# One residual product of the second tile in the place of three products on ones

**Profile.** How to read it: one execution, slowest core, us unless ns; L and a number is a source line. 1 busy time by engine, 2 the same in 40 slices (tenths; PEclk the granted TensorE clock), 3 DMA queues, 4 the chain that set the end, 5 groups by cost and what they waited for, 6 DMA issues and landing times.

```text
span 733.2 us, 9071 instructions
## 1 busy us (share of the span) xinstructions
PE 706.7 (96%) x3414; PEld 368.0 (50%) x3414; DVE 222.9 (30%) x783; ACT 144.1 (20%) x389; POOL 22.1 (3%) x44
## 2 busy tenths in 40 slices
PE   8999999999999998999999999999999999998995
PEld 7885646433333333335788966647433333333331
DVE  0155656312102111205001288666312101210205
ACT  0105702211101101101101278702111101110100
POOL 1210010000000000000200000000000000000000
PEclk9999999999999999999999999999999999999998
DMA  8995065999999999998985330066999999999991
GB/s 319 415 381 198 1 259 213 406 417 428 427 426 429 427 429 426 426 390 306 386 328 198 132 128 3 7 253 252 411 420 426 427 429 426 427 429 427 427 380 76
DMA packets 35084, 240.41 MB, mean 328 GB/s; under 512 B 2896, under 2 KB 5280, under 8 KB 23904
## 3 DMA queue, kind: packets, MB, share of 16 engines
q1 hardware_dynamic: 33024, 232.86, 78.1%
q0 software_dynamic: 2016, 6.95, 2.4%
HBM read 236.65 MB, written 3.15 MB: 327 GB/s over the span
## 4 chain that ended last, share of the span: by engine, by line
PE 80%; DMA 14%; DVE 4%; SPq 1%; issue 1%; ACT 0%; DVEq 0%
PE bank L975 36%; DMA weight_slots<-in_moe_w 11%; PE bank L868 8%; PE bank L1267 8%; PE bank L994 5%; PE bank L1116 3%; PE bank L922 2%; DMA tokens<-in_moe_w 2%; PE bank L1096 2%; PE bank L1407 1%; DVE work L2105 1%; PE bank L1285 1%; DMA weight_slots<-in_mla_w_in 1%; PE bank L1169 1%; PE bank L1344 1%; PE bank L1218 1%
## 5 line engine op out<-in xcount | busy, mean ns | idle before, releaser
L975 PE MATMUL bank<-weight_slots,work 128*64 128x512 f32 x960 | 210.8, 593 | 3.5 <-DMA weight_slots<-in_moe_w 2.4
L975 PEld LDWEIGHTS bank<-weight_slots,work 128*64 128x64 f32 x960 | 68.6, 137 | 140.5 <-issue 138.9
L975 PE MATMUL bank<-work 128*64 128x512 f32 x448 | 127.1, 594 | 5.4 <-DMA tokens<-in_moe_w 4.1
L1433 ACT ACTIVATE work<-bank 128x256 f32<-128x256 f32 (+5 forms) x104 | 48.5, 494 | 229.1 <-PE bank L1030 150.7
L975 PEld LDWEIGHTS bank<-work 128*64 128x64 f32 x448 | 39.5, 137 | 87.6 <-issue 86.0
L1918 DVE TENSOR_TENSOR work<-work,bank 128x512 f32<-128x512 f32 x16 | 11.0, 688 | 215.5 <-PE bank L975 215.5
L868 PE MATMUL bank<-weight_slots,work 128*128 128x512 f32 x128 | 59.8, 604 | 0.0
L975 PE MATMUL bank<-tokens,work 128*64 128x512 f32 x128 | 56.5, 595 | 0.0
L1267 PE MATMUL bank<-tokens,weight_slots 128*128 128x256 f32 x256 | 55.7, 379 | 0.0
L994 PE MATMUL bank<-work 128*128 128x512 f32 x112 | 53.8, 606 | 0.0
L1267 PEld LDWEIGHTS bank<-tokens,weight_slots 128*128 128x128 f32 x256 | 48.6, 190 | 6.8 <-issue 0.2
(11 more groups left out here) (217 smaller groups left out, 648.2 us busy)
## 6 DMA issues: line engine op xcount, KB each, us to landing
weight_slots<-in_moe_w SPq DMA_DIRECT2D x48, 2048.0 KB, 23.2
work<-in_moe_w SPq DMA_DIRECT2D x28, 2048.0 KB, 22.3
weight_slots<-in_moe_w SPq DMA_DIRECT2D x32, 512.0 KB, 12.2
tokens<-in_moe_w SPq DMA_DIRECT2D x6, 2048.0 KB, 27.5
weight_slots<-in_moe_w SPq DMA_DIRECT2D x8, 1024.0 KB, 33.9
weight_slots<-in_nsa_w_in SPq DMA_DIRECT2D x4, 2048.0 KB, 18.7
weight_slots<-in_mla_w_o SPq DMA_DIRECT2D x2, 2048.0 KB, 32.2
weight_slots<-in_nsa_w_o SPq DMA_DIRECT2D x2, 2048.0 KB, 16.1
```

Of the source, the lines that this page charges most:

```text
L975: ins = pe.matmul(out[CAP * x:CAP * (x + 1), :], src(x, k), ws[x][:, k, cols], start=(k == 0), stop=(k == chunks - 1))
L1433: return act.activation(out, in_, ACT.Copy)
```

**Old kernel.**

| | before |
|---|---|
| time, median of 3 runs | 734.33 us (734.32 to 734.62) |
| the profiled execution's own time | 734.98 us |
| span in the profile | 733.2 us |
| PE (TensorE products) busy | 706.7 us, 96% |
| DVE (VectorE) busy | 222.9 us, 30% |
| ACT (ScalarE) busy | 144.1 us, 20% |
| DMA over the span | 240.41 MB, mean 328 GB/s |
| chain of work that ended last | PE 80%, DMA 14%, DVE 4% |

**Computes.**

```python
for i in range(DEPTH):                       # DEPTH = 2
    y = mla_mixer(x, ...) if i == 0 else nsa_mixer(x, ...)
    x = layer_norm(DN_ALPHA * x + y, ln1_g[i], ln1_b[i])
    y = hier_moe(x, ...)
    x = layer_norm(DN_ALPHA * x + y, ln2_g[i], ln2_b[i])

def hier_moe(x, wg, bg, we, be, w1, w3, w2):
    # the best group of 4, then the best 2 of its 4 experts, and their gates
    y = jnp.zeros_like(xt)
    for e in range(MOE_EXPERTS):             # 16
        hid = jax.nn.silu(xt @ w1[e]) * (xt @ w3[e])
        y = y + gate[:, e:e + 1] * (hid @ w2[e])
```

**Change tried.** In front of the second tile's list, the three products on ones are gone. In their place TensorE waits for the first half of the second tile's normalized tokens and then does the residual product of that tile's first half. After the first pair's `w3` products only the second half's residual product is left. This happens once in each layer.

```diff
-LIST_FILL = 3
...
                 gather(l, 0, (2, 3))
                 alpha_x(l, 0, (0,))
-                keep_clock(LIST_FILL, 0)
+                pe.wait_ge(x_ready, 2 * (NT * 2 * l + 1) + 1)
+                alpha_x(l, 1, (0,))
                 list_positions(l, 1)
                 expert_positions(l, 1)
                 alpha_x(l, 0, (1,))
...
                     elif not p:
-                        alpha_x(l, 1)
+                        alpha_x(l, 1, (1,))
```

**Effect.** New time over old: 1.0089, so slower.

The change made the kernel slower: 741.06 us median of 4 runs (739.2 to 743.7) against 734.48 us (734.32 to 734.76), a ratio of 1.0089 with a 95% interval of 1.0068 to 1.0109. The profiled execution took 743.7 us, its span is 741.8 us against 733.2.

What follows compares the result with a forecast made beforehand. The prediction took the stream of expert weights to bind both mixtures, so 0.20 us late at the list and up to 0.66 us early behind it vanish in weight waits: 0.0 us per layer, 734.3 us, range 733.7 to 734.8.

Steps and rivals of the forecast that it cites:

- Weights bind the mixtures: Both mixtures: the stream of expert weights binds, with a DMA share of 1.00 to 1.02 at 425 to 427 GB/s.
- what TensorE gains or loses in the first pair vanishes in its waits for them: Late in each layer: 0.20 us late and up to 0.66 us early are both smaller than a 1.9 us weight wait.
- The list slips by 0.20 us: Second tile's list: a residual product of 0.86 us replaces ones of 0.66 us, so it starts 0.20 us later.
- the new wait for normalized tokens costs nothing: Ahead of the second tile's list: its first half is normalized ahead of the routing, so the wait should cost nothing.
- The clock doesn't fall at the list: At the list, where the ones are gone: no clock fall expected; slower by over 0.2% had chance 0.03.
- The sum is 0.0 us: Each layer: the last weight tiles land when they do now and TensorE waits a little longer, so 0.0 us, 734.3 us.
- only a fall of the clock at the list could pass 0.2%: At the list: only a clock fall would pass 0.2% slower; the strongest other slower way, late first slots, gave 734.7 us.

**Why the prediction was wrong.**

The prediction was 734.3 us, with a range of 733.7 to 734.8 and a chance of 0.03 for a slower kernel. Measured were 741.06 us against 734.48. Step by step:

- Weights bind the mixtures, and what TensorE gains or loses in the first pair vanishes in its waits for them. This held. With the residual's move alone, the ones kept, the kernel took 734.37 us (one run) against 734.29 though its list started 0.87 us later behind the first residual product. In the changed kernel the 0.86 us saved behind the first pair's `w3` products came back as a wait of 0.88 us for a weight tile.
- The list slips by 0.20 us, and the new wait for normalized tokens costs nothing. Both held: two residual products take 1.71 us, where one and three products on ones took 1.52, and TensorE doesn't stand still between them.
- The clock doesn't fall at the list. It held there: the granted clock is 1.00 from 122 to 130 us.
- The sum is 0.0 us, and only a fall of the clock at the list could pass 0.2%. This is the step that failed. The sum had terms only for what the removed and added instructions do, and none for what their number does to the rest of TensorE's program. That term, put at nothing, measured 4.67 us of standing still behind the first layer's mixture and 2.81 us of products at the lower clock right behind it.

The main cause of the slower kernel: three float32 products fewer and one wait more are 11 instructions, and with everything moved up by 11, TensorE reaches the jump over the body for overflowing tokens, which is skipped with these inputs, before the 16 KB of its program with the landing place have been loaded. The jump starts at 339.0 us and takes 6.57 us where it took 0.46. The load runs at 343 us where it ran at 334, and TensorE's products stand still for 4.67 us. What shows it: with 11 instructions that only wait put at the start of the program, and the whole change kept, the kernel took 734.87 us (ratio 1.001 to the kernel before, interval 0.9997 to 1.0024), the load was back at 334 us and the jump took 0.46 us. With the kernel before left as it was but for three products on ones fewer at the very start, it took 740.72 us, the jump 6.80 us, and it had a gap of 4.89 us at the same place. With the changed kernel's skipped body shortened from 297 to 184 instructions the time was 734.39 us and the jump took 0.37 us; with the body of the kernel before lengthened to 521 the time was 739.9 us.

The wait for the load also shows in its timing. In the four kernels with a gap TensorE went on 1.40 to 1.44 us after a load had landed: the changed kernel (4.67 us of gap), the kernel before with the three products fewer at its start (4.89), the kernel before with only the three products at the list taken out (4.03) and the one with the longer body (3.13).

The Trainium skill bears on this in "Runtime: NRT & Kernel Launch", section "Instruction fetch mechanics": the sequencer loads its program in blocks of 16 KiB, 256 instructions, ahead of use and in order, and a taken branch whose target isn't loaded waits for a DMA load of it. The trace agrees with the size, 29 loads of 16.5 KB, and the jump of 6.57 us that ends behind a load agrees with the rule. In the kernel with the lengthened body the first layer's jump took 0.47 us, and TensorE first ran half of the products behind it and then stopped for 3.13 us, so there the missing block was the next one and not the one it landed in.

The gap brings a second cost. From its end on the granted clock was at 1.2 GHz, and the thirteen products on ones that follow took 5.71 us instead of 2.90. That seems to vary from run to run: the changed kernel's fastest run, 739.2 us at a mean clock of 0.995, is 4.7 us over the kernel before, which would be the gap alone, though that run has no trace; its slowest and profiled one, 743.7 us at 0.988, is 9.2 us over it. Of the 8.6 us by which the profiled spans differ, 4.67 are the gap, 2.81 the ones at half the clock, some 1.5 (an estimate, 3.00 us at half the clock) a second fall at 427 to 430 us, and 0.42 go back because the first layer's mixture ended earlier in this execution; that sums to 8.56. Whether the second fall belongs to the gap is open: the kernel with the 11 waits has no gap, and its clock is 0.86 over 420 to 430 us too.

Could it have been foreseen? The profile before has the jump, 0.46 us at 339.4, the instruction queue's rows and a load at 334 us that landed 4 us ahead of the jump. It doesn't show how close TensorE was to asking for that load too late. A fair forecast would have given the gap a chance of its own, with a price of one load's latency: in the kernel before the next load begins 4.4 us behind the jump and takes 1.1.

Two points stay open. The position was not tried in steps between 0 and 11, so the threshold is known only to lie there. It isn't sharp: of ten runs of the kernel with three products fewer at the start, three took 733.95 to 735.05 us, as if without the gap. And it is open what fills the 4.1 us from the jump to the start of the load, 339.0 to 343.1 us. The load's own transfer took 1.12 us, against 1.04 for the load at 334 us in the kernel before. The saturated DMA (share 1.05 at 399 GB/s in the gap) may have held it up; no run took the traffic away.

**What to carry to other kernels.**

In a long unrolled program with a jump over rarely used code, each edit ahead of the jump that changes the number of instructions, however far away, shifts what is loaded when TensorE gets there: here 11 instructions cost 4.7 us, and up to 4.5 more that the clock mostly accounts for. When an edit moves the end by more than its own work can, look in the waits for one with "issue" as its releaser behind a jump, read how long the jump's own record is (6.57 us here, 0.46 before), and compare the times of the instruction loads; then pad or unpad the program before the edit itself is judged. A short skipped body made it harmless here, 184 instructions instead of 297.

**What the runs showed of the hardware that was not expected.**

- Code that isn't loaded left TensorE without products for 4.67 us in the changed kernel, and for 4.89 and 4.03 us behind the same jump in two experiments; with the longer skipped body it was 3.13 us, in the middle of the thirteen products behind the jump. The jump's own record took 6.57, 6.80 and 5.93 us in the first three and 0.47 in the last. The load's own transfer was short, a share of 7.0% of 16 engines in 1 us, which is 1.1 us of one engine.
- The gap came 340 us behind an edit of three products at the start of the program.
- The clock's fall after a gap isn't the same in each, and the shortest gap had the longest: behind 4.67 and 4.89 us idle the thirteen products on ones took 5.71 us, behind 4.03 us they took 4.53 (345.26 to 349.79), without a gap 2.90. The granted clock over 345 to 352 us was 0.52, 0.53 and 0.76 in these three, and 0.50 behind the gap of 3.13 us.
